# Decoder block with a mixture of experts: the norm of the next x two attention steps later, stores of h2 alternating with loads of x

## The diff under test

On ScalarE the squares of the next x stand after attention steps 4 and 5 instead of 2 and 3, and its scaling after steps 7 and 8 instead of 6 and 7. VectorE's mean square follows in step 6 instead of 4, and GpSimd's rstd in step 5 instead of 3. SyncE, which issued four stores of h2 and then four loads of the next x, issues store and load of one block after the other.

```diff
@@ layer_vector, attention steps
                     if t >= 2:
                         pt_copy(s, t - 2)
-                    if t == 4 and s + 1 < NST:
+                    if t == 6 and s + 1 < NST:
                         mean_square_1(s + 1)
@@ layer_scalar, attention steps
                     if s + 1 < NST:
-                        if t in (2, 3):
-                            norm_squares(s + 1, (2 * t - 4, 2 * t - 3))
-                        if t in (6, 7):
-                            norm_scale(s + 1, (2 * t - 12, 2 * t - 11))
+                        if t in (4, 5):
+                            norm_squares(s + 1, (2 * t - 8, 2 * t - 7))
+                        if t in (7, 8):
+                            norm_scale(s + 1, (2 * t - 14, 2 * t - 13))
@@ layer_gpsimd, attention steps
                     scale_probs(s, t)
-                    if t == 3 and s + 1 < NST:
+                    if t == 5 and s + 1 < NST:
                         rstd_1(s + 1)
@@ layer_sync
                 for b in range(4):
                     if s > 0:
                         store_h2(r, b)
-                for b in range(4):
                     if s + 1 < NST:
                         if s > 0:
                             slot_done(r, b)
```

## The program it belongs to

```python
h = rms_norm(x, norm1_g[l]) * (1.0 + sc1) + sh1
q, k, v, gu, gv, ga, gb = jnp.split(h @ w_in[l], splits, axis=-1)
y_a = sliding_window_attention(q, k, v, positions, sinks[l], rel_bias)
y_b = spatial_gating(jax.nn.gelu(gu), jax.nn.gelu(gv), gm_ln_g[l], gm_ln_b[l], gm_w_s[l], gm_b_s[l])
merged = jax.nn.sigmoid(ga) * (y_a @ p_a[l]) + jax.nn.sigmoid(gb) * (y_b @ p_b[l])
x = x + g1 * (merged @ w_o[l])
h = rms_norm(x, norm2_g[l]) * (1.0 + sc2) + sh2
x = x + g2 * hierarchical_moe(h, ...)      # 32 experts, top 2 of a group
# after the layer: final rms_norm
```

## Baseline

| what | value |
|---|---|
| time, median of 3 runs | 2388.27 us (2370.79 to 2402.86) |
| the profiled execution: its time, its span | 2370.26 us, 2368.7 us |
| spans of the 8 cores | 2317.1 to 2368.7 us |
| busy share of the span: PE, DVE, ACT, POOL | 65%, 49%, 25%, 40% |
| software DMA queue (casts), hardware DMA queue | 62.0%, 15.9% of the 16 engines' span |
| DMA share, 654 to 696 us and 696 to 790 us | 1.00 and 0.67 |
| granted TensorE clock, 654 to 696 us and 696 to 790 us | 1.00 and 0.82 |
| loads of x, first and second together (64 issues) | 29.6 us median from issue to landing |

### One profiled run, no edit

One profiled execution on the slowest core, in us unless ns is written; L12 is line 12 of the kernel. 1 busy time (PEld: TensorE's weight loads), 2 busy tenths in 40 slices (PEclk: granted clock), 3 DMA queues, 4 the chain that ended last, 5 costly groups with the idle time before them and its releaser, 6 DMA issues. The chain is left out here.

```text
span 2368.7 us, 30748 instructions; the slowest of 8 cores (2317.1 to 2368.7 us)
## 1 busy us (share of the span) xinstructions
PE 1534.8 (65%) x9023; PEld 779.5 (33%) x9023; DVE 1154.0 (49%) x2098; ACT 591.0 (25%) x1271; POOL 956.1 (40%) x884
## 2 busy tenths in 40 slices
PE   0405759595885958849489760057999998899100
PEld 0102324252442524425235340023454444445000
DVE  6693635454654546545365543012443433334577
ACT  0002513423324243242323210011222222222122
POOL 1202324261442624426135324643554444443575
PEclk9757979797997979979799865578999999999655
DMA  9994987687796877968879950099875788968798
GB/s 175 181 169 101 109 151 94 152 126 124 148 130 150 135 124 139 133 147 126 124 117 146 138 98 2 11 311 279 289 242 156 222 245 253 282 195 288 257 324 292
DMA packets 98681, 407.68 MB, mean 172 GB/s; under 512 B 30485, under 2 KB 31189, under 8 KB 85720
## 3 DMA queue, kind: packets, MB, share of 16 engines
q0 software_dynamic: 53648, 278.69, 62.0%
q1 hardware_dynamic: 44872, 127.02, 15.9%
HBM read 649.88 MB, written 168.46 MB: 345 GB/s over the span
## 5 line engine op out<-in xcount | busy, mean ns | idle before, releaser
L471 PE MATMUL bank<-ht,win 128*128 128x512 bf16 x1600 | 405.1, 402 | 1.5 <-DVE ut L741 1.4
L1465 PE MATMUL bank<-wgu,xtt 128*128 128x512 bf16 x768 | 298.1, 388 | 52.1 <-DMA wgu<-wgub,idxw 32.6
L1467 PE MATMUL bank<-wgu,xtt 128*128 128x512 bf16 x768 | 297.6, 387 | 0.0
L1097 POOL TENSOR_TENSOR pn<-sx,small 128x1024 bf16<-128x1024 f32 (+1 forms) x64 | 119.3, 1865 | 431.2 <-DVE small L803 427.2
L471 PEld LDWEIGHTS bank<-ht,win 128*128 128x128 bf16 x1600 | 154.3, 102 | 193.7 <-issue 54.4
L1440 POOL DMA_INDIRECT wd<-wdnb,idxw x96 | 94.8, 988 | 283.7 <-PE bank L1489 268.1
L1512 DVE TENSOR_TENSOR act<-sg,bank 128x512 bf16<-128x512 f32 x96 | 66.1, 688 | 277.5 <-ACT sg L1538 231.7
L1489 PE MATMUL bank<-wd,actt 128*128 128x512 bf16 x768 | 185.8, 386 | 4.1 <-DVE actt L1521 4.1
L575 PE MATMUL bank<-pts,va 128*64 128x256 bf16 x252 | 29.4, 311 | 229.6 <-DVE pts L815 227.2
L1538 ACT ACTIVATE sg<-bank 128x512 f32<-128x512 f32 x96 | 57.3, 597 | 481.5 <-PE bank L1467 442.7
L982 ACT ACTIVATE sx<-sx,small 128x256 f32<-128x256 f32 (+1 forms) x256 | 125.9, 493 | 74.5 <-DVE small L791 74.4
(11 more groups left out here) (218 smaller groups left out, 2744.8 us busy)
## 6 DMA issues: line engine op xcount, KB each, us to landing
wgub<-w_gu POOLq DMA_DIRECT2D x32, 2048.0 KB, 24.9
xr<-x SPq DMA_DIRECT2D x64, 512.0 KB, 29.6
wdnb<-w_dn POOLq DMA_DIRECT2D x32, 1024.0 KB, 34.3
yss<-yo SPq DMA_DIRECT2D x96, 256.0 KB
x1s<-xr SPq DMA_DIRECT2D x32, 512.0 KB, 21.6
x<-x1s SPq DMA_DIRECT2D x32, 512.0 KB, 14.9
out<-y SPq DMA_DIRECT2D x32, 512.0 KB, 11.3
wad<-w_ada POOLq DMA_DIRECT2D x24, 512.0 KB, 20.9
```

The costliest lines, as they stand in the source:

```text
L471: mm = e.matmul(out=bk[:, :], lhsT=WIN[:, kc, col:col + 128], rhs=HT[:, kc, :], start=(kc == 0), stop=(kc == 7))
L1097: e.tensor_tensor(out=PN[t % 2][:, :, lo:256], in0=SX[t % 2][:, :, lo:256], in1=bc(rec4.unsqueeze(2), [128, 4, 256 - lo]), op=ALU.mult).th ...
L1465: e.matmul(out=banks[gb_][:, :], lhsT=XTt[i % 2][:, c, :], rhs=WGU[lane][:, 0, c, :], start=(c == 0), stop=(c == 7))
L1467: mm = e.matmul(out=banks[ub_][:, :], lhsT=XTt[i % 2][:, c, :], rhs=WGU[lane][:, 1, c, :], start=(c == 0), stop=(c == 7))
```

## A guess before measuring

The prediction took the whole core's stop for x, about 22 us in each of six stages, as the bound; 14 to 19 us saved, clock gain and later-load cost were taken as 15 us net: 2388 - 90 = 2298 us, range 2262 to 2345.

## Measured

The edit cost 2.9% of the run time.

| | before | after |
|---|---|---|
| median of the timed runs | 2379.53 us (2361.10 to 2402.86) | 2455.30 us (2435.19 to 2494.74) |
| ratio to before, 95% interval | | 1.0286 (1.0169 to 1.0404) |
| profiled execution | 2370.26 us | 2474.82 us |
| core 3: span | 2368.7 us | 2439.7 us |
| core 3: last store of h2 issued (end of the layer) | 1388.6 us | 1459.6 us |

The kernel became slower, by 1.7 to 4.0%. Some executions of a program come out a few per cent longer whatever the kernel, and all ratios here are taken without those, so they aren't the quotients of the medians. On it the whole difference arises before the layer ends: 71.0 us at the last store of h2 and 71.0 us at the end of the span.

What follows compares the result with a forecast made beforehand.

Steps and rivals of the forecast that it cites:

- the core stops for x at each stage's attention: ScalarE's squares after attention steps 2 and 3 wait for x: 133.3 us in six stages, about 22 us each.
- two steps of 5.56 us go in front of the wait: Attention steps moved before ScalarE's wait cover 11 us of each wait even if x lands no sooner: 67 us.
- the first two loads leave earlier: On SyncE, loads 0 and 1 of x no longer follow the last h2 stores and go out some 10 us earlier.
- loads 2 and 3 land about as before: They still wait for transposes, landing near 721; their square comes 17 us later, leaving 3 to 8 us of the 22.
- the term that should have given 14 to 19 us a stage: Cut in ScalarE's wait for x at each stage's attention: 14 to 19 us a stage, 84 to 114 in six.
- the third cast would now be issued before x lands: Counterweight at attention step 4: the cast of expert weights shares the DMA engines with x; no separate size given.
- 8 us more at the strongest: Full DMA engines hand the wait on: x 8 us later, output projection held 6 us; 2370 us, worse 2400; no separate chance.
- the second load of x, going out later: Scaling one step back issues it about 6 us later, which may leave 2 to 4 us of waiting for the output projection.
- the shorter stop would give about 2 us a stage of granted clock back: After the stop for x in each stage, less granted clock is lost: about 2 us a stage.
- the sum: Gains and costs at each stage's waits for x, taken as 15 us a stage net: 2388 - 90 = 2298 us.

## Looking back

### Why the prediction was wrong

The main cause: the third cast of expert weights came after the landing of x only by its place behind two other things, and the later norm let it go ahead of x. GpSimd issues it after attention step 4. Before, two things ahead of it needed x: the probabilities of the last steps, whose exps stood behind ScalarE's squares of x, and GpSimd's own rstd after step 3, which needs all four squares. So the cast went out 15 us after the stop of the core had ended, and the DMA queue stayed clear until x was there. With the squares two steps later, step 4 no longer waits, and the rstd stands behind the cast. The cast goes out at 732.50 us with x still under way, and blocks 2 and 3 of x land 71.3 and 78.8 us after issue instead of 53.6 and 47.8. With the cast alone put two steps later, the same kernel took 2300.65 us instead of 2455.30; with the cast alone put two steps earlier in the kernel before, that took 2540.47 us instead of 2371.43.

Point by point:

- That the core stops for x at each stage's attention, and that this bounds the place: right. Six waits, 133.3 us on core 3. When the wait grew by 162.6 us (third cast two steps earlier), the layer grew by 162.2. Small differences don't follow as closely: 19.7 us less of it, with the alternation alone, gave no difference clear of the noise.
- That two steps of 5.56 us go in front of the wait, and that the first two loads leave earlier: right. In the stage shown they leave 6.4 and 9.1 us after the first h2 store, where the first had left 20.4 us after it (669.29 - 648.92), and blocks 0 and 1 are squared without a wait. On four of the other cores block 1 was often late.
- That loads 2 and 3 land about as before and leave 3 to 8 us of waiting: this is the step that failed. They left 19.80 + 15.09 = 34.9 us in the stage shown and 198.2 us in all, so the term that should have given 14 to 19 us a stage took 11 us a stage more (198.2 - 133.3 = 64.9 us in six).
- That the third cast would now be issued before x lands: seen, but sized wrongly. The prediction took it as sharing the engines and gave x 8 us more at the strongest. Sharing goes by packets, 129 to 128, and a cast's packet of 32 KB keeps its engine about 4.7 us, so the queue of x comes nearly to a halt until the cast is through; loads 2 and 3 needed 18 and 31 us more than the same loads before. The trace of the kernel before had shown this: 47.8 to 53.6 us to landing under two casts, while the queue moved 1.75 MB in 10 us without one.
- That the second load of x, going out later, would hold the output projection by 2 to 4 us a stage: not seen with the change (33.1 and 32.2 us of VectorE's waits). By then the third cast was over, and that load landed in 3.3 to 5.4 us. The price came from 29.6 us, the median of first and second loads together; in the stage shown the second loads had landed in 9.5 to 13.8 us. The wait did come when the cast was put after step 6: 60.3 us on core 3 and 103.5 us on core 5.
- That the shorter stop would give about 2 us a stage of granted clock back: the stop grew, and so this wasn't tested; no row gives the 2 us. The granted clock was 0.67 over 700 to 730 us before, and 0.65 over 730 to 775 us after, in stretches that hold the stop.

The predicted 2298 us is near what the change brings once the cast is kept behind x, 2300.65 us, but that the two agree is luck. The wait for the first load fell to 4 to 48 us, about as the sum had it (3 to 8 us in six stages); but 36 to 144 us of waiting stood at the second load, where the sum had 2 to 4 us a stage, and the kernel before took 2371.43 us in that comparison, not 2388.

Two rivals fell. The alternation of stores and loads alone gave a ratio of 0.9974 (0.9907 to 1.0041), and the later norm alone 1.0287 (1.0132 to 1.0443), as much as both on the slowest core. Over all cores the alternation does add to it: ScalarE's wait for x is 151.8 us with the norm alone and 203.9 with both. That the later norm by itself is too late for the output projection is out as well: with the cast moved, it is faster with the norm in the same place.

What stays open: with the later norm alone the cores of one execution split, from 80.6 to 230.4 us of waiting. Whether a stage waits goes with whether the second cast has landed when the third goes out (1.4 us at most in the 12 stages in which it had landed 3.7 us or more before, 18.3 us or more in the other 36), but no run took apart why the second lands after 52.2 us in one stage and after 78.0 in another. Nor did a run tell apart the two things that had held the cast back, ScalarE's stop and GpSimd's rstd. A kernel with the third cast held back by exactly the landing of x, and by nothing else, wasn't tried either.

### What to carry to other kernels

Before a wait for a transfer is hidden behind more work, look for what is issued during that work: a stop may be what keeps a bulk transfer of another queue from starting ahead of the one that is waited for. The order of two transfers that matters for time should be made by a wait or by the place of the issue, not left to a stall or to another instruction that happens to stand ahead. Read the time to landing of the loads that are waited for, in their own stretch: over the whole kernel the median of all loads of x on core 3 fell from 29.6 to 6.9 us, while those that the core waited for in the stage shown rose to 71.3 and 78.8.

### What the hardware showed that was not expected

A queue with small packets is starved by one with large packets far beyond equal shares: 129 packets with 0.23 MB against 128 with 3.15 MB in the same 30 us. A load of x of 0.5 MB took 3.3 to 9.0 us when it was issued ahead of its stage's casts, and 71.3 and 78.8 us beside three casts, the third issued 8 us before the second had landed. And in a program without any exchange between its cores, a race of a few us went one way on one core and the other way on another: with the later norm alone the cores of one execution ended at 2234.3 and 2428.8 us, and 149.8 of these 194.5 us are the difference in their waits for x.
